# Gathering the next round's tokens among a pair's last down tiles, light tokens and extras as one operand

## What was changed

The light tokens' matrix and that of the extras become neighbours in one operand of 96 columns, `PMLX`, gathered by one set of matmuls into banks 2 and 3. In a pair the two gathers that are left move: the small one between the two heavy tiles of the last down step, the heavy one between those and the light tiles. A narrow round's gathers stay where they are. ScalarE copies the small gather out in four parts instead of two.

```diff
-        PMH, PMX, PML = at(11776, TT, P), at(12032, TT, EXTRA), at(16640, TT, NARROW)
+        PMH, PMLX = at(11776, TT, P), at(20480, TT, NARROW + EXTRA)
+        PML, PMX = PMLX[:, :, 0:NARROW], PMLX[:, :, NARROW:NARROW + EXTRA]
...
-            def gather_light():
+            def small_bank(i, n):
+
+                return PS[2 + i][:, 0:4 * n].rearrange("p (k n) -> p k n", k=4)
+
+            def gather_small(n):
 
                 for k in range(KD):
                     for t in range(TT):
-                        mm = pe.matmul(bank(2, KD)[:, k, :], H[:, t, P * k:P * k + P], PML[:, t, :], start=t == 0, stop=t == TT - 1)
+                        mm = pe.matmul(small_bank(k // 4, n)[:, k % 4, :], H[:, t, P * k:P * k + P], PMLX[:, t, 0:n], start=t == 0, stop=t == TT - 1)
                 mm.then_inc(sem("light_gathered"), 1)
 
             def gather_heavy():
 
-                for k in range(KD):
-                    for t in range(TT):
-                        mm = pe.matmul(PS[3][:, 32 * k:32 * k + 32], H[:, t, P * k:P * k + P], PMX[:, t, :], start=t == 0, stop=t == TT - 1)
                 for k in range(KD):
                     for t in range(TT):
                         mm = pe.matmul(bank(k // 4, 4)[:, k % 4, :], H[:, t, P * k:P * k + P], PMH[:, t, :], start=t == 0, stop=t == TT - 1)
...
                         pe.wait_ge(sem("pick_ready"), g + 2)
-                        gather_light()
+                        gather_small(NARROW + EXTRA)
                         gather_heavy()
...
-                def tiles(kind, c, turned=None):
+                def tiles(kind, c, turned=None, last=False):
 
                     heavy(kind, c, 0)
                     if turned is not None:
                         turn_hidden(turned)
+                    if last:
+                        pe.wait_ge(sem("pick_ready"), r + 2)
+                        gather_small(NARROW + EXTRA)
                     heavy(kind, c, 1)
+                    if last:
+                        gather_heavy()
                     for h in range(2):
                         light(kind, c, h)
...
-                        tiles("w2", c - 2, MOE_CHUNKS - 1 if c == MOE_CHUNKS else None)
+                        tiles("w2", c - 2, MOE_CHUNKS - 1 if c == MOE_CHUNKS else None, c == MOE_STEPS - 1)
...
-                pe.wait_ge(sem("pick_ready"), r + 2)
-                gather_light()
-                gather_heavy()
 
                 pe.wait_ge(sem("ye_ready"), r + 1)
...
+            def tokens_small(r):
 
                 act.wait_ge(sem("light_gathered"), r + 1)
-                act.activation(XGF, bank(2, KD), ACT.Copy).then_inc(sem("light_x"), 1)
+                for i in range(2):
+                    small = PS[2 + i][:, 0:4 * (NARROW + EXTRA)].rearrange("p (k n) -> p k n", k=4)
+                    act.activation(XGF[:, 4 * i:4 * i + 4, :], small[:, :, 0:NARROW], ACT.Copy)
+                    ins = act.activation(XGX[:, 4 * i:4 * i + 4, :], small[:, :, NARROW:NARROW + EXTRA], ACT.Copy)
+                ins.then_inc(sem("light_x"), 1)
...
                 act.wait_ge(sem("heavy_gathered"), r + 1)
-                act.activation(XGX, PS[3][:, 0:SEQ].rearrange("p (k n) -> p k n", k=KD), ACT.Copy)
```

More of the change, by code:

```diff
@@ L691, in moe_tensor @@
             pe.wait_ge(sem("route_ready"), 5)
-            gather_light()
+            gather_small(NARROW)
             pe.wait_ge(sem("modr_ready"), 8)
@@ L996, in moe_scalar, with tokens_first @@
                 ch.step(act.activation(PW[:, 1, t:t + 1], M8[:, t, 1:2], ACT.Exp, bias=PW[:, 0, t:t + 1]), sem("pair_exp"))
-            def tokens_light(r):
-                act.wait_ge(sem("light_gathered"), r + 1)
-                act.activation(XGF, bank(2, KD), ACT.Copy).then_inc(sem("light_x"), 1)
+            def tokens_first():
+                act.wait_ge(sem("light_gathered"), 1)
+                for i in range(2):
+                    ins = act.activation(XGF[:, 4 * i:4 * i + 4, :], PS[2 + i][:, 0:SEQ].rearrange("p (k n) -> p k n", k=4), ACT.Copy)
+                ins.then_inc(sem("light_x"), 1)
+            def tokens_small(r):
+                act.wait_ge(sem("light_gathered"), r + 1)
+                for i in range(2):
+                    small = PS[2 + i][:, 0:4 * (NARROW + EXTRA)].rearrange("p (k n) -> p k n", k=4)
+                    act.activation(XGF[:, 4 * i:4 * i + 4, :], small[:, :, 0:NARROW], ACT.Copy)
+                    ins = act.activation(XGX[:, 4 * i:4 * i + 4, :], small[:, :, NARROW:NARROW + EXTRA], ACT.Copy)
+                ins.then_inc(sem("light_x"), 1)
             def tokens_heavy(r):
                 act.wait_ge(sem("heavy_gathered"), r + 1)
-                act.activation(XGX, PS[3][:, 0:SEQ].rearrange("p (k n) -> p k n", k=KD), ACT.Copy)
                 for i in range(2):
@@ L1009, in tokens_heavy @@
                 ins.then_inc(sem("xg_high"), 1)
-            tokens_light(0)
+            tokens_first()
             def narrow(g):
@@ L1028, in narrow @@
                         act.activation(MHTN[(s - 1) % 2][:, m, :], bank(7, 4)[:, m, :], ACT.Copy).then_inc(sem("hid_turned"), chunks)
-                tokens_light(g + 1)
+                tokens_small(g + 1)
                 tokens_heavy(g)
@@ L1054, in mid @@
                         silu(c)
-                tokens_light(r + 1)
+                tokens_small(r + 1)
                 tokens_heavy(r)
```

## What the kernel has to compute

```python
x = x + gt2 * moe_swiglu(modulate(rmsnorm(x, g_ffn), sh2, sc2),
                         w_router[j], b_router[j], moe_w1[j], moe_w3[j], moe_w2[j])
```

## The kernel as it stood

| | before |
|---|---|
| time, median of 3 (lowest to highest) | 2500.13 us (2498.17 to 2501.82) |
| the profiled execution: its time / its span | 2496.05 us / 2494.2 us |
| TensorE busy | 2320.4 us (93%) |
| VectorE / ScalarE busy | 1135.9 us (46%) / 743.0 us (30%) |
| bytes moved, mean rate | 644.89 MB, 259 GB/s |
| chain of waits: TensorE / DMA / VectorE | 72% / 16% / 7% |

### One profiled run, no edit

The page is one execution under the profiler, slowest core; times in us unless marked ns, Lnnn a source line. Parts: engine busy times, 40 slices in busy tenths (PEclk is TensorE's granted clock), DMA queues, the critical chain, the costliest instruction groups (busy, mean ns, idle before and its releaser), DMA issues.

```text
span 2494.2 us, 42295 instructions
## 1 busy us (share of the span) xinstructions
PE 2320.4 (93%) x17769; PEld 1647.6 (66%) x17769; DVE 1135.9 (46%) x1860; ACT 743.0 (30%) x1132; POOL 217.5 (9%) x247
## 2 busy tenths in 40 slices
PE   6998999999789899999999999989989998898998
PEld 2774759974334255447766776678668987555996
DVE  3405635542610111004554455465356668994673
ACT  2100535431100000003443344344345542103552
POOL 0400410001000000000000000000000035650000
PEclk9999999999899999999999999989999999999999
DMA  7826347557799999999999799945648555704552
GB/s 291 196 85 252 77 162 232 188 192 306 279 394 371 412 365 395 394 400 332 394 394 397 258 394 394 379 135 186 210 179 274 185 190 161 284 5 155 181 185 79
DMA packets 268075, 644.89 MB, mean 259 GB/s; under 512 B 12559, under 2 KB 102832, under 8 KB 249144
## 3 DMA queue, kind: packets, MB, share of 16 engines
q1 hardware_dynamic: 261720, 627.86, 68.8%
q0 software_dynamic: 5584, 12.28, 2.5%
q10 hardware_dynamic: 592, 2.15, 0.2%
HBM read 641.18 MB, written 1.05 MB: 257 GB/s over the span
## 4 chain that ended last, share of the span: by engine, by line
PE 72%; DMA 16%; DVE 7%; issue 2%; ACT 1%; SPq 1%; POOL 1%; DVEq 0%; POOLq 0%; ACTq 0%
DMA ring<-in_moe_w 14%; PE bank L1789 7%; PE bank L1806 5%; PE bank L1807 5%; PE bank L1808 5%; PE bank L1816 4%; PE bank L1818 4%; PE bank L1817 4%; PE bank L791 3%; PE bank L903 2%; PE bank L1850 2%; PE bank L2243 2%; PE bank L904 2%; PE bank L905 2%; PE bank L710 2%
## 5 line engine op out<-in xcount | busy, mean ns | idle before, releaser
L1327 DVE TENSOR_TENSOR w_low<-ring,w_high 128x1024 fp32r<-128x1024 f32 x168 | 198.5, 1220 | 186.3 <-ACT w_high L1067 186.3
L2721 DVE TENSOR_TENSOR ring_low<-ring,up_high 128x1024 fp32r<-128x1024 f32 x186 | 226.6, 1275 | 114.9 <-ACT up_high L2360 114.7
L1806 PE MATMUL bank<-ht_low,up_high 128*128 128x256 f32 x960 | 270.9, 282 | 0.0
L1067 ACT ACTIVATE w_high<-ring 128x1024 fp32r<-128x1024 f32 x168 | 169.9, 1054 | 244.3 <-DMA ring<-in_moe_w 206.8
L2360 ACT ACTIVATE up_high<-ring 128x1024 fp32r<-128x1024 f32 x186 | 182.6, 1046 | 85.5 <-PE bank L1818 73.5
L1806 PEld LDWEIGHTS bank<-ht_low,up_high 128*128 128x128 f32 x960 | 180.2, 188 | 1.6 <-issue 0.8
L1807 PE MATMUL bank<-ht_high_cf_up,up_high 128*128 128x256 f32 x640 | 180.1, 281 | 0.0
L1808 PE MATMUL bank<-ht_high_cf_up,ring_low 128*128 128x256 f32 x640 | 178.0, 278 | 0.0
L1789 PE MATMUL bank<-HT,ring 128*128 128x256 f32 x704 | 159.0, 388 | 6.8 <-ACT HT L2335 4.7
L1789 PEld LDWEIGHTS bank<-HT,ring 128*128 128x128 f32 x704 | 136.9, 195 | 29.3 <-ACT HT L2335 7.3
L791 PE MATMUL bank<-ring,arena 128*32 128x128 f32 x4480 | 143.1, 278 | 3.9 <-issue 3.9
(11 more groups left out here) (478 smaller groups left out, 4140.7 us busy)
## 6 DMA issues: line engine op xcount, KB each, us to landing
ring<-in_moe_w SPq DMA_DIRECT2D x336, 1024.0 KB, 13.1
ring<-in_w_ada SPq DMA_DIRECT2D x48, 1024.0 KB, 7.4
ring<-in_ada_w SPq DMA_DIRECT2D x48, 1024.0 KB, 5.1
ring<-in_ffn_w_up SPq DMA_DIRECT2D x44, 1024.0 KB, 5.1
ring<-in_ffn_w SPq DMA_DIRECT2D x33, 1024.0 KB, 5.4
ring<-in_ret_w_in SPq DMA_DIRECT2D x24, 1024.0 KB, 5.2
ring<-in_ffn_w_down SPq DMA_DIRECT2D x22, 1024.0 KB, 4.9
ring<-in_w_in SPq DMA_DIRECT2D x12, 1024.0 KB, 9.5
```

The lines of the kernel that those rows point to most:

```text
L1067: act.activation(WH[half % SPLIT][:, :], slot(moe_first + i)[:, HALF * (q % 2):HALF * (q % 2) + HALF], ACT.Copy)\
L1327: dve.tensor_tensor(out=WL[half % SPLIT][:, :], in0=slot(i)[:, HALF * (q % 2):HALF * (q % 2) + HALF], in1=WH[half % SPLIT][:, :], op=ALU.s ...
L1806: pe.matmul(o, high, HT_LOW[:, k, :], start=k == 0, stop=False)
L2721: dve.tensor_tensor(out=low_of(base + tile, q), in0=slot(base + tile)[:, HALF * q:HALF * q + HALF], in1=high_of(part, n), op=ALU.subtract) ...
```

## Forecast, written ahead of the run

Weight stream late in rounds and TensorE at turns were taken as alternating limits. Narrow rounds 9.2, three pairs 8.3 and clock 1.6 us gave about 19 us off 2500.1: 2481 us, range 2474 to 2490.

## On the chip

Run time went down by 1.1%.

The changed kernel takes 2472.36 us, the median of 4 runs (2469.83 to 2477.33); the kernel before took 2499.49 us over 4 runs. The ratio is 0.9893 with a 95% interval of 0.9876 to 0.9910, so the change saves 22.5 to 31.0 us. The profiled execution is the slowest of the four, 2477.33 us with a span of 2475.5 us.

What follows compares the result with a forecast made beforehand.

Steps and rivals of the forecast that it cites:

- the clock's term: Wide ends: half of the heavy gather's slowdown (5.28 against 3.65 us) won, 2 x 0.8; narrow rounds: 4.6 of each 5.0 us.
- A gather is paid per weight load: All gathers: 96 columns as one operand cost what 64 did, and the separate extras pass disappears.
- Two narrow rounds win 4.6 us each: First two rounds: dropping the extras pass saves 5.0 us each, 4.6 counted because low clock hits following work; 9.2 us together.
- The mid pair wins 3.55 - 0.8 us: One of three pair turns: the dropped extras pass saves 3.55 us, VectorE's uncovered last product costs about 0.8 us.
- The two wide turns win 2.75 us each: The other pair turns: 3.55 us saved less 0.8 us uncovered, plus 0.8 us of clock in each wide end.
- Moving the gathers removes no TensorE work: Pair ends: gathers among the last down tiles save no work and uncover VectorE's last product, about 0.8 us a pair.
- The strongest way to slower: Pair turns: gathers delay release of the last tiles, starving the stream 7.3 us three times; about 2513 us, slower 0.05.

## Afterwards

### Why the prediction was right in direction and too small

The forecast was 2481 us, 19 us less, in a range of 2474 to 2490. Measured were 2472.36 us, 27 us less, just outside the range.

**The main cause.** The separate pass over the 32 columns of extras is gone, and with it two costs. One is its 32 weight loads, about 3.55 us in each of five rounds, 17.8 us. The other is TensorE's clock, 10.2 us. In the kernel before, the granted clock fell to 0.50, the 1.2 GHz level, in that pass or right behind it in four of five rounds, while TensorE was gathering without a pause; in the kernel after it stayed at 1.00 in the gathers of all five. These are the windows of 2 us of the kernel before in its first narrow round (TensorE's busy time comes first, the clock third from the end):

```profile
776.00:778.00 2.00, 2.00 (x13) 2.00 (x13) 0.00 (x0) 0.00 (x0) 0.00 (x0) 0.59 1.05 438
778.00:780.00 2.00, 2.00 (x11) 2.00 (x11) 0.00 (x0) 0.00 (x0) 0.00 (x0) 0.50 0.98 410
780.00:782.00 2.00, 2.00 (x11) 2.00 (x11) 0.00 (x0) 0.00 (x0) 0.00 (x0) 0.50 1.04 422
782.00:784.00 2.00, 2.00 (x15) 2.00 (x14) 0.00 (x0) 0.00 (x0) 0.00 (x0) 0.71 0.45 188
```

What is missing to 1.00 adds up to 0.41 + 0.50 + 0.50 + 0.29 = 1.70; times 2 us that is 3.4 us of full speed lost, or 6.8 us at half clock. Added up in the same way the four falls of the kernel before cost 3.4 + 3.4 + 1.7 + 1.7 = 10.2 us. The heavy gathers of the two narrow rounds stood in it and took 5.46 and 5.29 us, where the kernel after needs 3.60 us:

```profile
779.52 5.46 PE bank L682 x32
...
892.52 5.29 PE bank L682 x32
```

That the clock is a cost by itself was shown by a kernel with as many passes as before, but over 96, 96 and 128 columns in place of 64, 32 and 128: it pushed more columns, kept its clock in the gathers of all five rounds, and took 2488.96 us beside 2501.27 us before, 12.3 us less (0.34 to 0.63%). The same kernel with 32 columns in the second of its three passes lost the clock in three rounds and took 2495.56 us. With the combined operand, no extra pass and the pairs' gathers left behind the last tiles 2473.78 us were measured beside 2498.76 us before, 25.0 us less. So 10 to 12 us of the win are the clock and the rest is the work.

The Trainium skill, "TensorE: Matmul & The Clock Gate", section "Why this matters for your kernels", ties a loss of clock in mid-kernel to idle gaps between bursts of matmuls. The trace of the kernel before shows a loss without such a gap: TensorE was busy 2.00 of 2.00 us in the windows in which its clock fell. The measurement decides.

**The step that failed** is the size of the clock's term. Put by causes, the forecast of 19 us was 5 x 3.55 = 17.8 us of weight loads, less 3 x 0.8 = 2.4 us of uncovered waiting, and only 3.7 us of clock: 4.6 - 3.55 = 1.05 us in each narrow round and 0.8 us in each wide turn. The clock was worth 10.2 us. The prediction had seen the low clock, but it left out the heavy gathers of the narrow rounds, which stood in it too, counted the wide ones by half, and took part of the rest to move on to following work. That the extras pass goes and that a low clock stands there to be won was right; the size of the clock's part was not.

**Point by point.**

- *A gather is paid per weight load, so 96 columns cost what 64 did.* Right: 3.55 us in the narrow rounds and 3.74 us in the pairs, where 64 columns took 3.52 and 3.71 us. The Trainium skill, "TensorE: Matmul & The Clock Gate", section "LDWEIGHTS (loading the stationary operand)", says that a load's time goes with the columns of the stationary operand; an estimate from its formula is 107 ns a load, 3.4 us for 32. The trace is near it, at 3.55 us.
- *Two narrow rounds win 4.6 us each.* Too small: they won 5.71 and 6.13 us. Only the extras' 5.0 us had been counted. The heavy gathers behind them, 5.46 and 5.29 us before and 3.60 us after, stood in the same low clock and were left out, and 0.4 us a round was taken off for a low clock that would stay, which it did not. That the saving lasts only where the weight stream idles was sound: each round's gathers got 6.83 us shorter (13.98 to 7.15 us), and 1.1 and 0.7 us of that were gone by the next point that the two traces share; before, the stream had lost about 5 us behind the first round's gathers (DMA share 0.60 and 0.37 in two windows of 5 us).
- *The mid pair wins 3.55 - 0.8 us.* Right: 2.77 us. In the kernel before the clock had not fallen there.
- *The two wide turns win 2.75 us each, and 0.8 us by half of the clock's loss.* Too small: 5.26 and 4.32 us. The heavy gather's loss went as a whole, 5.28 us to 3.77 us. Behind the first turn a stretch of low clock as the next round starts got shorter too (mean clock 0.54 from 1390.50 to 1398.00 us before, 0.77 from 1374.50 to 1382.00 us after, so 3.5 and 1.7 us of full speed lost); what sets its length the runs do not show.
- *Moving the gathers removes no TensorE work and uncovers VectorE's last product, 0.8 us a pair.* Right: 0.80 and 0.55 us of idle time, and without the move the combined operand took 2473.78 us, the same within the intervals. With the gathers moved but the extras kept as a pass of their own the kernel was slower than before, 2502.90 us against 2498.76 us; in its mid pair the low clock fell on eight matmul instructions of a weight tile, which took 3.33 us, and 1.87 us in the changed kernel.
- *The strongest way to slower, a stream starved by tiles released late (2513 us).* It did not happen: with the move the DMA share at the turn between the wide rounds was higher than without it (0.50 against 0.03 in one window), and the times were the same.

The sum by the traces: 5 x 3.55 = 17.8 us of weight loads and 10.2 us of clock, less 0.80 + 0.55 + 0.55 = 1.9 us uncovered, makes 26.1 us. The mixture won 24.2 us in the two profiled executions, 1.9 us less, about what the two narrow rounds lost again (1.8 us); the timed runs won 27.1 us (22.5 to 31.0). The prediction had the first term right and the third nearly, and put the second, the clock, at 3.7 us.

Still open is why the clock fell in 16 of the 20 rounds with a pass over 32 columns in the traces of seven kernels, one execution of each, and not in all, and whether the pass over 64 columns ahead of it has a part.

### What to carry to other kernels

When matmuls are paid per weight load, look for passes with the same stationary operand and put their moving operands side by side: a pass disappears, and the columns are nearly free. If a stretch of small matmuls is slower than the same form elsewhere in the trace, read the granted clock of exactly that stretch, and count everything that stands in the low clock, the neighbours too. Before work is moved to fill a starving stream, ask whether the stream sets the end at that place; here it didn't, and no gain from the move could be measured.

### What the runs showed that was not expected

TensorE's clock can fall in a stretch in which the engine never pauses: 2.00 of 2.00 us busy, with 2.00 us of weight loads, at a granted clock of 0.50. In the traces of seven kernels this came in 16 of 20 rounds that had a pass over 32 columns, and in none of 15 that had only passes over 96 and 128 columns, five of which had as many weight loads. Of two kernels that differ only in this, the one that pushed three times the columns in its second pass was the faster one: repeating 96 columns took 2488.96 us, repeating 32 of them 2495.56 us.
